# Prompt attention in units of up to 1024 keys over two score banks

## The edit

A unit now has up to 1024 keys, cut at multiples of 1024 from the first key, so 192 units: 128 of them lie over two neighbouring banks, 64 in one. One take and one keep instruction cover the whole unit. Scores, scans, products, transposes and copies go in pieces of up to 512 keys, aligned to the loaded chunks: 320 pieces, the one of later keys first. Of the four banks two double buffers are made; a bank is scored again when the scan of its former piece is done. Units run singly, no longer in pairs of two heads; VectorE makes the copies of the last piece of each unit of the pair's first head (96, before 107 units). The buffer for odd query blocks becomes part of the one for all.

```diff
-        KB = 4
-        CW_ = KB * P
+        KB, UB = 4, 8
+        CW_, UW = KB * P, UB * P
         PAIRS, CHUNKS, CRING = H0 // 2, NT // KB, 6
-        Z, A, LT, LA = 4, 4, 3, 4
+        A, AT, TAKES, LT = 4, 6, 3, 3
...
-        left_odd = sb("left_odd", [P, 2, 2 * CW_ + 1])
+        aT = sb("aT", [P, AT, KB, P])
+        take = [sb("take0", [P, UW])]
         skip(early.V + KB * W0 * 4)
-        take = sb("take", [P, A, CW_])
+        take += [sb(f"take{i}", [P, UW]) for i in (1, 2)]
         a = sb("a", [P, A, CW_])
...
-        p_z = [ps(f"z{i}") for i in range(Z)]
+        p_z = [ps(f"z{i}", (P, UW)) for i in range(2)]
...
-        units = [(pr, t, j, hh) for pr in range(PAIRS) for t in range(NT) for j in range(t // KB + 1) for hh in range(2)]
+        units = [(pr, t, j, hh) for pr in range(PAIRS) for t in range(NT) for j in reversed(range(t // UB + 1)) for hh in range(2)]
...
+        def keys(n):
+            t, j = units[n][1:3]
+            return UB * j, min(UB * (j + 1), t + 1)
+
+        def diagonal(n):
+            return units[n][2] == units[n][1] // UB
+
+        pieces, pieces_of = [], []
+        for n in range(N):
+            lo, hi = keys(n)
+            parts = [(n, at, min(at + KB, hi)) for at in range(lo, hi, KB)][::-1]
+            pieces_of.append(range(len(pieces), len(pieces) + len(parts)))
+            pieces += parts
+
+        def end_of(t):
+            return ODD_END if t < UB and t % 2 else END
+
+        def left_at(n, k):
+            t = units[n][1]
+            return end_of(t) - (t + 1 - k) * P
+
+        def at_of(n):
+            return buffer_of[n] // 2, buffer_of[n] % 2 * CW_
+
+        buffer_of, bank_user, scored_after, used_at = [], {}, [], [-4, -3, -2, -1]
+        for n in range(N):
+            wide = len(pieces_of[n]) == 2
+            z = min((0, 2), key=lambda b: max(used_at[b], used_at[b + 1])) if wide else min(range(4), key=lambda b: used_at[b])
+            buffer_of.append(z)
+            scored_after.append([])
+            for p in pieces_of[n]:
+                bank = z + (1 if wide and p == pieces_of[n][0] else 0)
+                scored_after[n].append(bank_user.get(bank))
+                bank_user[bank], used_at[bank] = p, n
+
+        def scans_to(p):
+            return p + 1
...
+        def last_reader(n, lo, hi):
             pr, t, j, hh = units[n]
-            before = [(pr, t - 2)] if 2 <= t < 2 * KB else [(pr, t - 1)] if t >= 2 * KB else [(pr - 1, NT - 1 if t == 0 else 2 * KB - 1)]
-            if t == 2 * KB:
-                before.append((pr, t - 2))
-            over = [first_of[b] + 2 * min(j + 1, b[1] // KB) + hh for b in before if b[0] >= 0]
-            return max(over, default=None)
-
-        def by_dve(n):
-            return n % 2 == 0 and n // 2 % 3 < 2
-
-        def turned_out(eng, n):
-            done = sum(by_dve(i) for i in range(n + 1))
-            if by_dve(n):
+            a0, a1 = left_at(n, lo), left_at(n, hi)
+            found = None
+            for p in range(pieces_of[n][0]):
+                m, klo, khi = pieces[p]
+                if units[m][3] == hh and left_at(m, klo) + 1 < a1 and a0 <= left_at(m, khi):
+                    found = p
+            return found
...
+        def by_dve(p):
+            n = pieces[p][0]
+            return units[n][3] == 0 and p == pieces_of[n][-1]
...
+        def aT_free(eng, p):
+            if p >= AT:
+                eng.wait_ge(s_av, pieces[p - AT][0] // 2 + 1)
...
+                if scored_after[n][i] is not None:
+                    pe.wait_ge(s_scan, scans_to(scored_after[n][i]))
+                z, at = at_of(n)
+                at += (lo - keys(n)[0]) * P
+                out = p_z[z]
                 q = qk((pr * CHUNKS + t // KB) % CRING, hh)[:, 0, t % KB * P:(t % KB + 1) * P]
+                on_mask = diagonal(n) and i == 0
                 for part in (1, 2):
-                    at = lo
-                    while at < hi:
-                        c = at // KB
-                        to = min(hi, (c + 1) * KB)
-                        mm = pe.matmul(out[:, (at - lo) * P:(to - lo) * P], q,
-                                       qk((pr * CHUNKS + c) % CRING, hh)[:, part, (at - c * KB) * P:(to - c * KB) * P],
-                                       start=(part == 1 and at == lo), stop=(part == 2 and j > 0 and to == hi))
-                        at = to
-                if j == 0:
-                    mm = pe.matmul(out[:, (hi - lo - 1) * P:(hi - lo) * P], ident_b[:, :], mask[:, :], start=False, stop=True)
-                mm.then_inc(s_z, 1)
-
-            def turn(n):
-                pr, t, j, hh = units[n]
-                lo, hi = keys(t, j)
-                pe.wait_ge(s_a, n + 1)
-                if n >= 2:
-                    turned_out(pe, n - 2)
+                    mm = pe.matmul(out[:, at:at + (hi - lo) * P], q,
+                                   qk((pr * CHUNKS + lo // KB) % CRING, hh)[:, part, 0:(hi - lo) * P],
+                                   start=(part == 1), stop=(part == 2 and not on_mask))
+                if on_mask:
+                    mm = pe.matmul(out[:, at + (hi - lo - 1) * P:at + (hi - lo) * P], ident_b[:, :], mask[:, :],
+                                   start=False, stop=True)
+                if p == pieces_of[n][-1]:
+                    mm.then_inc(s_z, 1)
...
+            for n in range(N + LT + 3):
+                if n < N:
+                    score(n, 0)
+                if 0 <= n - LT < N:
+                    turn(pieces_of[n - LT][0])
+                if n < N and len(pieces_of[n]) == 2:
+                    score(n, 1)
+                if n % 2 and 0 <= n - LT - 2 < N:
+                    times_v((n - LT - 2) // 2)
+                if 0 <= n - LT < N and len(pieces_of[n - LT]) == 2:
+                    turn(pieces_of[n - LT][1])
...
                 act.wait_ge(s_z, n + 1)
-                if n >= A:
-                    act.wait_ge(s_a, n - A + 1)
-                act.activation(take[:, n % A, 0:w], p_z[n % Z][:, 0:w], ACT.Sigmoid, scale=HD ** -0.5,
+                if n >= TAKES:
+                    act.wait_ge(s_a, pieces_of[n - TAKES][-1] + 1)
+                act.activation(take[n % TAKES][:, 0:w], p_z[z][:, at:at + w], ACT.Sigmoid, scale=HD ** -0.5,
                                bias=bias[:, 0, h:h + 1]).then_inc(s_take, 1)
-                act.activation(p_z[n % Z][:, 0:w], p_z[n % Z][:, 0:w], ACT.Sigmoid, scale=-(HD ** -0.5),
+                act.activation(p_z[z][:, at:at + w], p_z[z][:, at:at + w], ACT.Sigmoid, scale=-(HD ** -0.5),
                                bias=bias[:, 1, h:h + 1]).then_inc(s_keep, 1)
...
+            for n in range(N + LT):
+                old = [p for p in pieces_of[n - LT] if not by_dve(p)] if n >= LT else []
+                for p in old[:1]:
+                    turned(p)
+                if n < N:
+                    weights(n)
+                for p in old[1:]:
+                    turned(p)
...
+            def set_odd_end(pr):
+                at_least(dve, s_a, end_readers(pr))
+                dve.memset(left[:, :, ODD_END:ODD_END + 1], 1.0).then_inc(s_one, 1)
...
+                z, z_at = at_of(n)
+                for p in pieces_of[n]:
+                    _, lo, hi = pieces[p]
+                    w, at, first = (hi - lo) * P, left_at(n, lo), z_at + (lo - keys(n)[0]) * P
+                    dve.wait_ge(s_keep, n + 1)
+                    if p > pieces_of[n][0]:
+                        dve.wait_ge(s_scan, p)
+                    elif not diagonal(n):
+                        dve.wait_ge(s_scan, pieces_of[n - 2][-1] + 1)
+                    elif end_of(t) == ODD_END:
+                        dve.wait_ge(s_one, pr + 1)
+                    over = last_reader(n, lo, hi)
+                    if over is not None:
+                        dve.wait_ge(s_a, over + 1)
+                    dve.tensor_tensor_scan(left[:, hh, at:at + w][:, ::-1], p_z[z][:, first:first + w][:, ::-1],
+                                           one[:, 0:1].to_broadcast([P, w]), left[:, hh, at + w:at + w + 1],
+                                           ALU.mult, ALU.bypass).then_inc(s_scan, 1)
...
+            for n in range(N + LT + 4):
+                for p in pieces_of[n - LT] if LT <= n < N + LT else []:
+                    if by_dve(p):
+                        turned(p)
+                if n < N:
+                    scan(n)
+                if n % 2 == 0 and 0 <= n - LT - 3 < N:
+                    out((n - LT - 3) // 2)
+                if n < N and n == first_of[units[n][0], 0] + 1:
+                    set_odd_end(units[n][0])
...
+                pool.wait_ge(s_scan, scans_to(p))
+                if p == 0:
                     pool.wait_ge(early.s_gate, 16 * NG)
-                if n >= A:
-                    pool.wait_ge(s_at, n - A + 1)
-                pool.tensor_tensor(a[:, n % A, 0:w], take[:, n % A, 0:w], buf[:, hh, at + 1:at + 1 + w],
+                if p >= A:
```

(105 more changed lines are left out.)

10 lines of the change are left out of this document (removed).

## The program it belongs to

```python
def stick_breaking_block(q, k, v, bias, q_pos, k_pos):
    z = jnp.einsum('bqhd,bkhd->bhqk', q.astype(f32), k.astype(f32)) / math.sqrt(SB_HEAD_DIM)
    z = z + bias.astype(f32)[None, :, None, None]
    mask = k_pos[None, :] < q_pos[:, None]
    log_keep = jnp.where(mask, jax.nn.log_sigmoid(-z), 0.0)
    suffix = lax.cumsum(log_keep, axis=3, reverse=True) - log_keep
    a = jnp.where(mask, jnp.exp(jax.nn.log_sigmoid(z) + suffix), 0.0)
    return jnp.einsum('bhqk,bkhd->bqhd', a, v.astype(f32))
```

## Where the time went without the edit

| | |
|---|---|
| median of three runs | 3046.53 us (3041.86 to 3049.42) |
| the profiled execution, its own time | 3042.75 us |
| its span | 3041.1 us, 56357 instructions |
| PE busy over the span | 2888.2 us (95%) |
| VectorE (DVE) | 1568.4 us (52%) |
| ScalarE (ACT) | 1200.0 us (39%) |
| GpSimd (POOL) | 772.8 us (25%) |

### Its profile

The page is one execution under the profiler, slowest core; times in us unless marked ns, Lnnn a source line. Parts: engine busy times, 40 slices in busy tenths (PEclk is TensorE's granted clock), DMA queues, the critical chain, the costliest instruction groups (busy, mean ns, idle before and its releaser), DMA issues. The chain is left out here.

```text
span 3041.1 us, 56357 instructions
## 1 busy us (share of the span) xinstructions
PE 2888.2 (95%) x21173; PEld 2489.2 (82%) x21173; DVE 1568.4 (52%) x2410; ACT 1200.0 (39%) x2965; POOL 772.8 (25%) x1153
## 2 busy tenths in 40 slices
PE   8999999999999988999899999999996999987999
PEld 6787899988888877755699999998985888876866
DVE  5562134158888964321355555552116777765252
ACT  6421111169999953332321121121225666653000
POOL 2330000046666632122000000000005666641020
PEclk9999999999999999999999999999997999998999
DMA  4443111361440247789721222222234656545243
GB/s 145 130 142 118 45 36 49 99 173 67 104 102 5 67 154 246 247 301 335 228 65 63 63 81 67 63 77 74 71 96 111 149 151 186 140 109 163 87 123 116
DMA packets 402537, 368.80 MB, mean 121 GB/s; under 512 B 83060, under 2 KB 326721, under 8 KB 397141
## 3 DMA queue, kind: packets, MB, share of 16 engines
q1 hardware_dynamic: 387737, 331.67, 37.0%
q0 software_dynamic: 10240, 33.56, 3.3%
q10 hardware_dynamic: 4320, 0.37, 0.1%
HBM read 250.86 MB, written 114.84 MB: 120 GB/s over the span
## 5 line engine op out<-in xcount | busy, mean ns | idle before, releaser
L1993 PE MATMUL D_ps_y<-D_x_hi,D_w_hi 128*128 128x416 f32 x1280 | 454.3, 355 | 5.6 <-PEq L130 3.5
L1995 PE MATMUL D_ps_y<-D_x_hi,D_w_lo 128*128 128x416 f32 x1280 | 452.2, 353 | 0.0
L1994 PE MATMUL D_ps_y<-D_x_lo,D_w_hi 128*128 128x416 f32 x1280 | 448.6, 350 | 0.0
L1103 DVE TENSOR_TENSOR_SCAN B_left<-B_ps_z,B_left,B_one 128x512 f32<-128x512 f32 (+3 forms) x272 | 289.8, 1110 | 81.6 <-ACT B_ps_z L1068 79.2
L1153 POOL TENSOR_TENSOR B_a<-B_take,B_left 128x512 f32<-128x512 f32 (+3 forms) x272 | 255.8, 958 | 125.3 <-PE B_ps_a L1022 82.9
L1993 PEld LDWEIGHTS D_ps_y<-D_x_hi,D_w_hi 128*128 128x128 f32 x1280 | 241.6, 189 | 7.9 <-issue 3.8
L1995 PEld LDWEIGHTS D_ps_y<-D_x_hi,D_w_lo 128*128 128x128 f32 x1280 | 241.2, 188 | 3.4
L1994 PEld LDWEIGHTS D_ps_y<-D_x_lo,D_w_hi 128*128 128x128 f32 x1280 | 241.0, 188 | 2.8
L1066 ACT ACTIVATE B_take<-B_ps_z,B_bias 128x512 f32<-128x512 f32 (+3 forms) x320 | 208.1, 651 | 27.0 <-PE B_ps_z L1012 19.1
L1068 ACT ACTIVATE B_ps_z<-B_ps_z,B_bias 128x512 f32<-128x512 f32 (+3 forms) x320 | 200.4, 626 | 0.0
L2197 DVE SCALAR_TENSOR_TENSOR D_out<-D_ext,D_tap,D_out 128x2048 f32<-128x2048 f32 x72 | 169.3, 2352 | 2.5
(11 more groups left out here) (487 smaller groups left out, 6722.1 us busy)
## 6 DMA issues: line engine op xcount, KB each, us to landing
scratch_strips<-D_out SPq DMA_DIRECT2D x32, 1040.0 KB, 4.8
scratch_turned<-A_turned SPq DMA_DIRECT2D x64, 256.0 KB, 3.0
D_w_raw<-in_w_in_odd SPq DMA_DIRECT2D x32, 512.0 KB, 6.0
B_qk<-scratch_turned SPq DMA_DIRECT2D x23, 384.0 KB, 9.9
scratch_mixT<-A_gate SPq DMA_DIRECT2D x8, 1040.0 KB, 3.9
D_x_lo<-scratch_xT SPq DMA_DIRECT2D x5, 1664.0 KB, 11.2
A_x<-in_x_prompt SPq DMA_DIRECT2D x16, 512.0 KB, 4.1
C_pg_held<-in_cache_k SPq DMA_DIRECT2D x32, 256.0 KB, 3.6
```

What stands on the lines that cost most here:

```text
L1103: dve.tensor_tensor_scan(buf[:, hh, at:at + w][:, ::-1], p_z[n % Z][:, 0:w][:, ::-1], one[:, 0:1].to_broadcast([P, w]), buf[:, hh, at + w: ...
L1993: pe.matmul(dst, w_hi[:, slot, k, :], x_hi[n][:, k, :], start=(k == 0), stop=False)
L1994: pe.matmul(dst, w_hi[:, slot, k, :], x_lo[n][:, k, :], start=False, stop=False)
L1995: mm = pe.matmul(dst, w_lo[slot][:, k, :], x_hi[n][:, k, :], start=False, stop=(k == KC - 1))
```

## Forecast, written ahead of the run

PE and ScalarE were taken to set the attention stage's pace, VectorE close behind; after the change VectorE limits, near 425 of 455 us. At best 30 us won, half let go, leaving 15: likeliest 3031 us, range 3005 to 3075.

## Measured

New time over old: 1.0118, so slower.

| | before | after |
|---|---|---|
| median of four runs | 3045.06 us (3041.86 to 3049.42) | 3081.93 us (3077.96 to 3082.92) |
| ratio, with its 95% interval | | 1.0118, 1.0100 to 1.0135 |
| profiled execution: own time, span | 3042.75, 3041.1 us | 3077.96, 3076.1 us |
| first scan of the stage starts at | 633.71 us | 636.68 us |
| last copy of an output chunk in the stage starts at | 1092.13 us | 1131.45 us |

What follows compares the result with a forecast made beforehand.

Steps and rivals of the forecast that it cites:

- 38 us off ScalarE by fewer sigmoids: Attention stage, ScalarE: 256 of 640 sigmoid instructions removed, some 0.15 us of each estimated as fixed, so 38 us come off.
- 6 back for more copies: Attention stage, ScalarE: it gets 11 more copies, which give about 6 us back.
- The scan chain: VectorE, 128 wide units: the lower scan waits for the upper one, at 0.1 to 0.17 us, adding 13 to 22 us.
- The 28 us off the PE: PE: aligned keys take score matmuls from 928 to 640; weight loads of 191 ns, half hidden, so about 28 us off.
- at best 30 us to win: Attention stage: VectorE becomes the limit, near 425 us of today's 455, so at best 30 us are won.
- The term for the missing slack: Attention stage: four banks become two double ones, no slack is left, so half of the gain goes, 15 us.
- The ring behind that term: One wide unit's scans to the next's: score matmuls, sigmoids and hand-overs, about 3.0 us, as long as VectorE's scans and half a copy.
- the jitter of three nearly full engines: Attention stage: eight blocks' 3.4 us stretch by 0.25, 128 times, 32 us, to 3078 us; chance of slower 0.27.

## Looking back

### Why the prediction was wrong

**What it got right.** The forecast took 38 us off ScalarE by fewer sigmoids and gave it 6 back for more copies. In the timeline a sigmoid over 1024 columns is followed 0.99 to 1.02 us later by the next instruction, where two over 512 took 1.14, and ScalarE's busy time fell by 29.0 us. The Trainium skill, VectorE: DVE Perf Modes, in its section on the TRN2 errata, gives ScalarE 172 cycles plus one per element at 1.2 GHz for PSUM sources, by which I estimate 570 ns for 512 and 997 ns for 1024; the trace agrees, with 0.57 and about 1.00 us. The scan chain, in which the lower of a unit's two scans waits for the upper one's last value, was forecast at 13 to 22 us on VectorE; two chained scans took 2.66 us where two unchained took 2.46, by which I estimate 25.6 us over 128 units, a little more. The 28 us off the PE are not shown: its weight loads fell by 38.5 us, but they overlap the matmuls, and the PE's own busy time fell by 5.8.

**The step that failed.** The forecast saw at best 30 us to win, found no slack left between the engines, and wrote: "every engine works in order, so I let half of the gain go: 15 us." The gain was not halved but lost, and more than as much again with it: the forecast was 3031 us, the measured time 3081.93, above the range's 3075. The term for the missing slack was mis-sized, because it was priced as a share of the gain and not by what four separately handed-over banks had been worth. With nothing but the hand-over made joint, the kernel before got 39.7 us slower. The ring behind that term also lacked a link. It went from the scores to the sigmoids, the scans and back, 3.0 us long, as long as VectorE's own work. But ScalarE's copies of transposed weights stand in its list ahead of the sigmoids, and the transposes stand in the PE's list behind a score that waits for a scan; the forecast put no wait there, and ScalarE waited 77.7 us for transposes, where it had waited 3.2.

One rival of the forecast, with 3078 us, came near in size: the jitter of three nearly full engines would stretch the time of eight blocks of 128 keys by 0.25 us. It counted 128 times eight blocks; the stage's 1088 are 136 times eight, so that its own rule gives 34 us and 3080. The stage took 36.4 us longer, 0.27 us for eight. That the size fits may be luck, as no run shows the reason to be jitter: the four stretches between the changed kernel's output copies take 17.4, 20.7, 41.5 and 43.9 us in the third pair of heads, and the first three take 17.4, 20.4 and 41.4 in the fourth, so the loss comes back alike.

**The main cause, as far as it is shown.** Slack between engines was given up: one sigmoid over two banks hands both of them to VectorE together, and only when both are scored. With the kernel before left as it was but for that hand-over (both scores awaited, two takes, two keeps, then both scans) it took 3083.9 us, 39.7 above its own time and as slow as the changed kernel; it has neither the new units nor fewer instructions. In its stage alone, from first scan to last output copy, the profiled execution shows 33.0 us more, the changed kernel's 36.4. So the price of a joint hand-over in the old order is shown. That the changed kernel pays it in the same way is not. In both, VectorE waits far longer for the keeps, 51.7 us in the changed kernel and 75.7 in the old one with the joint hand-over, in place of 17.1. But in the changed kernel the PE's score loads also wait 65.1 us for scans (before 3.5) and ScalarE's copies 77.7 us for transposes (before 3.2); in the old kernel with the joint hand-over these are 17.6 us and none. Over the stage ScalarE is busy 28.8 us less than before the change, the PE 8.9 less and VectorE 8.1 more: what was saved on ScalarE and the PE went into waits.

**What it isn't alone.** In the changed kernel itself the parts don't come apart so cleanly. With the sigmoids and hand-overs put back to pieces of 512 keys it took 3068.2 us; with the lower scan started from 1, without the upper one's last value and the wait for it, 3070.2; with both 3062.3, so 19.7 us came back; 18.7 above the kernel before measured beside it stay open. They are not in the long stretch of products with V on the PE (splitting it gave 3064.8 us on top of both and 3085.6 alone). Counting the distance between scores and transposes in pieces in place of units (3090.3 us) and making the two units of a query block more equal in size (3087.0 us) won nothing either. Nor do the buffers that the change resized show a wait: in the changed kernel none is listed for a free take buffer, a free buffer of transposed weights, or a reader of the running product. Among what is left is the order of the lists by single units: ScalarE now makes a copy of transposed weights ahead of a unit's sigmoids, where the kernel before made a pair's sigmoids first, and with both causes taken away it still waits 42.2 us for transposes, before 3.2. That this order is the rest is only argued; it wasn't tried, and the cause of these 18.7 us stays open.

The Trainium skill, Advanced Engine Details and Errata, advises in TRN2 Errata large tiles of 512 or 1024 elements, to keep the overhead between instructions small. The instruction time here agrees; the kernel's time doesn't follow it, as the measured 3081.93 us show.

### What to carry to other kernels

Before fusing instructions over two buffers, write the ring that recycles them as a sum (produce, hand over, use, free), with everything that stands ahead in each engine's list, and compare it with buffers times the slowest engine's period. If nothing is left over, don't take half of the gain: here a saving of fixed cost on a nearly full engine turned into waits on its neighbours. To price a hand-over, make it coarser in the old kernel with nothing else changed: that one run showed its price more clearly here than undoing parts of the new one. Then compare the waits too, as an equal time need not come by the same path. Don't compare stretches between output events when the distance from input to output differs; compare sums over a whole period.

### What the runs showed of the hardware

Two scans of 512 columns of which the second starts from the last value of the first, and waits for it by a semaphore, took 2.66 us together, 0.10 more than twice the 1.28 us of one. Two that don't depend on each other took 2.46: they overlapped, starting 1.18 us apart at 1.26 us each. The PE's granted clock was 0.99 on average over the stage in both kernels, nearly all of the 2.4 GHz level, with the PE busy 453.2 of 458.4 us before the change and 444.3 of 494.8 after it.
